# Three products of ones ahead of each score product in the attention steps without value products

### Which function is being tuned?

```python
def trunk_layer(xl, xc, c, c_ctx, lp, li, need_ctx):
    ...
    xl = xl + 0.5 * ml[2] * swiglu(modulate_in(xl, g[0], ml[0], ml[1]), f_in[0], f_out[0])
    ...
    ol, oc = token_mixer(modulate_in(xl, g[1], ml[3], ml[4]), modulate_in(xc, g[1], mc[3], mc[4]), lp, li, need_ctx)
    ...

def diff_attend(q, k, v, lam):
    b, h2, nq, _ = q.shape
    s = jnp.einsum('bhqd,bhkd->bhqk', q, k).astype(jnp.float32)
    p = jax.nn.softmax(s, axis=-1).reshape(b, h2 // 2, 2, nq, k.shape[2])
    w = p[:, :, 0] - lam * p[:, :, 1]
    return jnp.einsum('bhqk,bhkd->bhqd', w.astype(v.dtype), v)

def na_mixer(zl, zc, rpb, need_ctx):
    ...
    p = jax.nn.softmax(s, axis=-1)
    ...
    o = jnp.einsum('bhrqjk,bhrjkd->bhrqd', p_loc, vb) + jnp.einsum('bhrqc,bhcd->bhrqd', p_ctx, vc)
```

### What was edited?

Ahead of each score product of a picked step PE waits until ACT has copied out the sums of all groups of value products that have ended, and then issues three matmuls of ones with ones, 128x128 by 256 columns, into columns 768 to 1023 of `outs`, which nothing reads. They stand ahead of the wait for the exponentials.

```diff
+            def keep_clock(place, n):
+                for _ in range(n):
+                    pe.matmul(place[:, TOK:1024].rearrange("p (a q) -> p a q", a=2), ones_r[:, :],
+                              ones_r[:, :].rearrange("p (a q) -> p a q", a=1).to_broadcast([P, 2, P]), start=True, stop=True)
...
                 def scores(k, s):
                     kind, h, tiles, ctx, _ = steps[k]
+                    if k in sparse:
+                        pe.wait_ge(sems["head_out"], 4 * layer + sparse[k])
+                        keep_clock(outs, 3)
                     if k:
                         t.wait("exp")
...
                 jobs = value_jobs(with_ctx)
+                working = {k for *_, first, n_iter in jobs for k in range(first, first + n_iter)}
+                ends = [max(first + n_iter for kind, h, _, first, n_iter in jobs if (kind, h) in group)
+                        for group in ((("na", 0),), (("na", 1),), (("diff", 0), ("diff", 1)), (("diff", 2), ("diff", 3)))]
+                sparse = {k: sum(end <= k for end in ends) for k in range(jobs[0][3], len(steps)) if k not in working}
```

### What does the profiler show before the change?

How to read it: one execution, slowest core, us unless ns; L and a number is a source line. 1 busy time by engine, 2 the same in 40 slices (tenths; PEclk the granted TensorE clock), 3 DMA queues, 4 the chain that set the end, 5 groups by cost and what they waited for, 6 DMA issues and landing times.

```text
span 2894.7 us, 40748 instructions
## 1 busy us (share of the span) xinstructions
PE 2791.9 (96%) x15252; PEld 2526.8 (87%) x15252; DVE 1643.1 (57%) x2857; ACT 811.7 (28%) x1100; POOL 307.7 (11%) x293
## 2 busy tenths in 40 slices
PE   7999999999988999999999999999999988999998
PEld 6999999989754789999999899999997954788887
DVE  4666577667747567756776762222236767533334
ACT  4221122132446332211221322122223356322222
POOL 0000000031337100000000000000003246000000
PEclk8999999999987999999999999999999998999999
DMA  5333333321221123333332232111212311223232
GB/s 226 125 131 114 109 123 122 125 74 66 55 50 31 45 72 116 133 115 110 122 134 98 77 133 75 56 58 65 72 45 96 75 41 32 73 94 102 87 102 80
DMA packets 64420, 265.04 MB, mean 92 GB/s; under 512 B 9024, under 2 KB 11968, under 8 KB 54848
## 3 DMA queue, kind: packets, MB, share of 16 engines
q1 hardware_dynamic: 52800, 188.56, 19.6%
q0 software_dynamic: 11520, 75.11, 7.9%
HBM read 252.89 MB, written 2.10 MB: 88 GB/s over the span
## 4 chain that ended last, share of the span: by engine, by line
PE 89%; DVE 6%; ACT 2%; issue 2%; POOL 0%; DMA 0%; SPq 0%; DVEq 0%; ACTq 0%; POOLq 0%
PE ps L1728 81%; PE ps L2066 1%; PE ps L2084 1%; DVE nmax L1538 1%; PE ps L2005 1%; PE ps L2050 1%; DVE w_lo L1150 1%; PE ps L1756 1%; PE ps L2008 1%; PE ps L2000 1%; DVE y_lo L1234 0%; ACT w_hi L750 0%; DVE e_sb L1563 0%; PE ps L2017 0%; ACT probs_t L1050 0%
## 5 line engine op out<-in xcount | busy, mean ns | idle before, releaser
L1728 PE MATMUL ps<-y_hi,w_hi 128*128 128x384 f32 (+2 forms) x3184 | 905.2, 349 | 32.0 <-DVE y_lo L1234 16.3
L1728 PE MATMUL ps<-y_lo,w_hi 128*128 128x384 f32 (+2 forms) x3184 | 894.0, 345 | 0.0
L1728 PE MATMUL ps<-y_hi,w_lo 128*128 128x384 f32 (+2 forms) x3184 | 893.6, 345 | 0.0
L1728 PEld LDWEIGHTS ps<-y_hi,w_hi 128*128 128x128 f32 x3184 | 580.1, 189 | 70.2 <-DVE y_lo L1234 21.8
L750 ACT ACTIVATE w_hi<-w_raw 128x1024 fp32r<-128x1024 f32 (+1 forms) x290 | 327.0, 1127 | 1066.5 <-PE ps L1728 1056.4
L1728 PEld LDWEIGHTS ps<-y_lo,w_hi 128*128 128x128 f32 x3184 | 583.7, 189 | 24.8
L1728 PEld LDWEIGHTS ps<-y_hi,w_lo 128*128 128x128 f32 x3184 | 583.9, 189 | 23.5 <-issue 0.2
L1150 DVE TENSOR_TENSOR w_lo<-w_raw,w_hi 128x1024 fp32r<-128x1024 f32 (+1 forms) x290 | 383.6, 1323 | 314.8 <-ACT w_hi L750 311.5
L1165 DVE SCALAR_TENSOR_TENSOR mod_acc<-mod_raw,cact,mod_acc 128x256 f32<-128x256 f32 x896 | 360.0, 477 | 0.0
L1728 PE MATMUL ps<-h_hi,w_hi 128*128 128x384 f32 (+2 forms) x1254 | 355.4, 343 | 0.0
L1728 PE MATMUL ps<-h_lo,w_hi 128*128 128x384 f32 (+2 forms) x1254 | 353.0, 341 | 0.0
(11 more groups left out here) (236 smaller groups left out, 1921.7 us busy)
## 6 DMA issues: line engine op xcount, KB each, us to landing
w_raw<-in_w_up SPq DMA_DIRECT2D x176, 512.0 KB, 3.4
mod_raw<-in_w_mod POOLq DMA_DIRECT2D x64, 1024.0 KB, 5.1
w_raw<-in_w_down SPq DMA_DIRECT2D x64, 704.0 KB, 4.1
w_raw<-in_w_in SPq DMA_DIRECT2D x36, 512.0 KB, 3.3
mod_start<-in_w_mod SPq DMA_DIRECT2D x8, 1024.0 KB, 19.1
w_raw<-in_w_out SPq DMA_DIRECT2D x16, 512.0 KB, 3.5
stack<-qk_hi SPq DMA_DIRECT2D x48, 96.0 KB, 2.1
band<-in_rpb POOLq DMA_DIRECT2D x16, 224.0 KB, 6.8
```

Of the source, the lines that this page charges most:

```text
L1728: mm = pe.matmul(slot[s][:, at:at + b - a], w[s][:, k, :], r[:, k, a:b], start=(opens and n == 0), stop=(closes and n == 2))
```

### What were the times without the change?

| | before |
|---|---|
| time, median of 3 runs | 2907.9 us (2895.71 to 2909.02) |
| profiled execution: its time, span | 2896.4 us, 2894.7 us |
| mean granted TensorE clock | 0.978 |
| busy share: PE, PEld, DVE, ACT, POOL | 96%, 87%, 57%, 28%, 11% |
| chain that ended last: PE, DVE, ACT, issue | 89%, 6%, 2%, 2% |
| PE ps<-stack,stack 128x512 (scores, diff), x64 | 37.4 us busy |
| PE ps<-probs_t,v_sb 128x512 (values, diff), x96 | 53.7 us busy |

### What was expected?

In the picked attention steps PE was taken to wait for exponentials, with the rest of the low-clock stretch paced by DVE. Products +5 to 6, wait +3 to 4, clock -5 to -8 us: near nothing; 2905 us, 8 in 10 between 2894 and 2915.

### Faster or slower?

New time over old: 1.0032, so close to no change.

| | before | after |
|---|---|---|
| median, 21 runs each | 2901.94 us | 2910.44 us |
| ratio of after to before | | 1.0032, 95% interval 1.0022 to 1.0042 |
| profiled execution: span | 2894.7 us | 2902.9 us |
| mean granted TensorE clock | 0.978 | 0.985 |

The ratio is 9.3 us at 2901.94 us (6.4 to 12.2). The 2907.9 us of before that stood ahead of the prediction was the median of three runs; 21 runs on the same footing as the change give 2901.94. One run of the change, 3106.13 us at a granted clock of 0.843, is left out of the ratio (the median in the table counts it).

A forecast was written before the change was run, and what follows sets the result against it.

The forecast's parts named there:

- the wait: Five attention steps behind a finished product group: waiting for the copy costs about 1 us each, partly covered, +3 to 4 us.
- the products: 16 attention steps of both layers: 96 added products, 11.5 us at full clock, half taken as hidden, +5 to 6 us.
- the clock: In or just behind the picked steps: filler holds the granted clock in some places only, -5 to -8 us.
- 1 to 2 us either way: Whole kernel: the sum of the terms is near nothing, smaller than the 13 us between the runs of before.
- The strongest way to the other side: Clock held throughout, also over the following value products, and filler hidden entirely in PE's waits: about 2893 us.

### Why was the prediction wrong: the wait was priced as a copy?

**The outcome.** The change made the kernel 9.3 us slower (ratio 1.0032, 1.0022 to 1.0042). Main cause: the new wait of PE for ACT's copy of the sums, at the five of the 16 picked steps that stand right behind a finished group of value products. By the trace of the kernel with the wait alone more than half of it arises at one of them, step 9 of layer 0. With the wait alone and none of the products the kernel took 2909.31 us against 2899.24, 10.1 us slower; with products and wait in the other eleven steps only, where the copy has long been done, it took 2893.19 us, 4.9 us faster; with both in the five steps only, 2909.73 us, 10.1 us slower.

**What was predicted.** 2905 us, from 5 to 6 us for the products, 3 to 4 us for the wait, 5 to 8 us back from the clock, and 0.86 for a change within 0.5%. The median, 2910.4, lies in the range given (2894 to 2915) and the ratio within 0.5%, but the kernel is slower beyond its uncertainty where the prediction had it 3 us below the 2907.9 us of three runs. The terms do not give that sign: they add up to anything between nothing and 5 us slower, which is neither "1 to 2 us either way" nor 3 us faster. The base was high as well: 21 runs give 2901.9. That the two costs, 8 to 10 us as predicted, come near the measured 10.1 us is luck: the products cost next to nothing, and the wait nearly all of it.

**The term that failed: the wait, "+3 to 4 us", measured 10.1 (6.7 to 13.6).** The prediction found the right five steps and then priced each at about 1 us, from a copy of 0.71 us. The trace of after has 10.4 us of idle PE at them, 2.1 us each. By the trace with the wait alone, against that of before, the price was about right at four of the steps: the time between the exponentials on either side of the copy grew by 0.9 to 1.4 us at each, and from copy to copy, or to the end of the attention, these stretches are only 0.3 to 0.9 us longer (the profile with products and wait in the five steps has two of them 2.5 us longer, so this part is less sure). It failed at step 9 of layer 0, where 5.4 us arise: from the copy there to the next one it is 36.1 us where it was 30.6. Two things were left out.

The first is what stands ahead of the copy in ACT's order. Before the change the score product waited only for the first tile's exponentials, so scores and maxima of one step ran beside exponentials and copy of the step before; now copy, score product and maximum stand in a row. At step 9 two more instructions, 1.56 us, stand between the exponentials and the copy, so the first score product comes 2.3 us later. ACT's gap before its next exponentials grew from 0.69 to 4.17 us at step 9, and from 0.27 to 1.70 us at step 15. The second is the clock: in the 10 us from the copy of step 9 on the granted clock was 0.58 where it was 0.81 before, and six transposes took 1.48 us where they took 0.82.

All profiles agree on the place: this piece took 34.3 to 37.0 us in the three kernels with the wait and 29.8 to 30.7 us in the four without it. They do not agree on the clock, which was 0.83 behind the stall in the change itself, with the piece 3.6 us longer; how much of the 5.4 us is the delay and how much the clock, no run separated. Making the score product wait for the second tile's exponentials but not for the copy left the time unchanged (ratio 0.9994, 0.9984 to 1.0004), though PE sat idle for 1.89 us at step 15 in that run as well; at step 9 those exponentials end just when PE gets there, so that run leaves the costly step nearly as it was. So the cost arises with the copy and what stands ahead of it. The two profiled executions, with the wait alone and before, differ by 7.3 us of span; the attention of layer 0 is 6.0 us longer (196.1 against 190.1), that of layer 1 0.9 us (136.2 against 135.3).

**The products: "+5 to 6 us", measured near nothing.** They are issued ahead of the wait for the exponentials and fill it. Thirty of them, in the five steps, added nothing to the wait alone (both ratios 1.0035), and going from 66 to 132 in the eleven steps added 1.7 us by the ratios, within the intervals. The likeliest value of this term is well under what was predicted, though its intervals are several us wide.

**The clock: "-5 to -8 us", borne out in kind, and at its low end in size.** Before, the granted clock falls to half speed (0.50 in one window of 10 us, that is 1.2 GHz) where PE waits between short products; with the products in the eleven steps it is 0.96 over the last 122 us of layer 0's attention where it was 0.82, four value products take 1.93 us where they took 3.12 by the same view, and the kernel gains 4.9 us (0.6 to 9.3). The mean granted clock of the whole kernel was 0.985 to 0.990 in all 12 runs of that kernel, 0.973 to 0.982 in 35 of before. No run changed the clock alone, so that it is the reason for the gain is argued and not shown. The Trainium skill, "TensorE: Matmul & The Clock Gate", section "HAM oscillation — how this bites in real kernels", says that PE falls back to half rate when waits come between short bursts of matmuls. Its case is waits for transfers. The trace of before shows the same fall, to 0.50, with waits for ACT and DVE, none of them longer than 2.2 us in layer 0's attention. In the change as made the clock over the same stretch was 0.90; that the stalls took the rest is one profile's word.

**The strongest way to the other side** was a gain to 2893 us, with the clock held and the filler hidden. With the eleven steps alone the kernel took 2893.19 us, but the agreement is in part luck: from 2907.9 us that forecast was a gain of 15 us, and against the 2899.24 us of before in the same series the gain is 4.9 us. I looked for the surprise on the faster side and worked out no way to a slower kernel.

**Why the wait is there.** The products write columns that nothing reads, so no data asks for it. The Trainium skill, "PSUM — Partial Sum Buffer", section "PSUM bank collisions raise a hardware error", says that two engines may not use one bank (512 f32 columns) in the same group of 32 partitions at once, whatever the addresses, and that the guard has to go by bank and not by address. Products and copy both use all 128 partitions. Columns 768 to 1023 of `outs` share a bank with columns 512 to 767, which the copy of layer 0 reads. No run here shows such a collision; the products without the wait were not tried. By the same rule the copy of layer 1, which reads columns 0 to 511, would not need the guard.

### What carries over to other kernels?

Work that fills idle time must not wait for anything that the work behind it did not wait for: the filler cost too little to measure, and its guard, at five places, cost 10 us. Price a new wait place by place, by what stands ahead of its signal in the other engine's queue and by which overlap it ends, and by the clock behind the stall, not by the length of the instruction that signals; and choose scratch space for filler so that no guard binds, or leave the filler out where it does. Read PE's new idle time as a hint only, and look at the gap on the engine that paces the loop.

### What did the runs show that was not expected?

- Idle time of the busiest engine can cost nothing inside a loop that another engine paces: with the wait for the second tile's exponentials PE sat idle 1.89 us at step 15 where it had been 0.72, and the kernel's time was that of before (0.9984 to 1.0004). With the wait for the copy PE's idle time was 0.5 to 0.7 us longer at each of four such steps and 2.3 us at a fifth where there had been next to none, and the kernel was 10.1 us slower.
- One stall of 2.3 us can cost more than its length: with the wait alone, the stretch behind step 9 of layer 0 was 5.4 us longer, and the granted clock in its first 10 us was 0.58 where it was 0.81. In the change itself it was 3.6 us longer at a clock that did not fall (0.83).
- 132 products of 256 columns, twice the number, cost no more than the runs can tell (0.9989 against 0.9983), though PE is counted as 96% busy over the span. The share is an average; before, PE was 63 and 78% busy in the two windows of 10 us with the low clock, and with the 132 products it was 82% busy over the last 124 us of layer 0's attention.
